# Five input tiles of the first out-projection strip are multiplied at the end of attention

**Profiler page.** How to read it: one execution, slowest core, us unless ns; L and a number is a source line. 1 busy time by engine, 2 the same in 40 slices (tenths; PEclk the granted TensorE clock), 3 DMA queues, 4 the chain that set the end, 5 groups by cost and what they waited for, 6 DMA issues and landing times. The chain is left out here.

```text
span 911.7 us, 14841 instructions; the slowest of 8 cores (907.1 to 911.7 us)
## 1 busy us (share of the span) xinstructions
PE 856.2 (94%) x5573; PEld 783.0 (86%) x5573; DVE 643.2 (71%) x1050; ACT 534.1 (59%) x897; POOL 171.2 (19%) x206
## 2 busy tenths in 40 slices
PE   5999999998989899899999999999998999999995
PEld 4878898997988889888899999999997898767774
DVE  3763543466988979898657575566676878889885
ACT  4652622427787797897455334433466655576774
POOL 1000000206575564633340000000010101100000
PEclk9999999998999999999999999999999999999998
DMA  8122323222000000010636577655431557289993
GB/s 243 62 78 70 116 78 96 76 81 65 1 9 1 2 9 1 1 47 1 194 130 208 166 243 228 187 156 160 127 99 42 184 191 231 80 237 313 321 316 122
DMA packets 44720, 113.40 MB, mean 124 GB/s; under 512 B 5716, under 2 KB 6648, under 8 KB 44640
## 3 DMA queue, kind: packets, MB, share of 16 engines
q1 hardware_dynamic: 43280, 110.52, 39.6%
q0 software_dynamic: 1072, 1.69, 0.8%
q10 hardware_dynamic: 288, 0.15, 0.1%
HBM read 111.83 MB, written 0.52 MB: 123 GB/s over the span
## 5 line engine op out<-in xcount | busy, mean ns | idle before, releaser
L147 PE MATMUL PS<-XH,WHI 128*128 128x512 f32 (+3 forms) x340 | 104.0, 343 | 4.3 <-DVE XL L2172 2.9
L3448 PE MATMUL PS<-XH,XL 128*128 128x296 f32 x472 | 105.8, 299 | 1.0 <-DVE XL L3396 0.9
L147 PE MATMUL PS<-XL,WHI 128*128 128x512 f32 (+3 forms) x340 | 101.7, 336 | 0.0
L147 PE MATMUL PS<-XH,WLO 128*128 128x512 f32 (+3 forms) x340 | 101.6, 336 | 0.0
L329 ACT CAST WHI<-W 128x1024 fp32r<-128x1024 f32 (+1 forms) x37 | 38.3, 1034 | 99.0 <-PE PS L147 70.5
L2927 DVE TENSOR_TENSOR rppr<-PS,rppr 128x384 fp32r<-128x384 f32 (+2 forms) x160 | 84.3, 558 | 13.3 <-ACT rppr L2712 12.7
L2712 ACT CAST rppr<-PS 128x384 fp32r<-128x384 f32 (+2 forms) x160 | 74.2, 485 | 27.6 <-PE PS L3061 25.7
L3448 PE MATMUL PS<-XL 128*128 128x296 f32 x280 | 83.7, 299 | 0.0
L2915 DVE TENSOR_REDUCE rnmr<-PS 128x1 f32<-128x640 f32 (+3 forms) x80 | 76.7, 959 | 8.1 <-PE PS L3050 7.2
L3448 PEld LDWEIGHTS PS<-XH,XL 128*128 128x128 f32 x472 | 78.9, 188 | 1.4 <-DVE XL L3396 1.2
L147 PEld LDWEIGHTS PS<-XH,WHI 128*128 128x128 f32 (+1 forms) x340 | 61.5, 187 | 10.9 <-DVE XL L2172 3.7
(11 more groups left out here) (532 smaller groups left out, 2297.1 us busy)
## 6 DMA issues: line engine op xcount, KB each, us to landing
lstridedr<-tail_w SPq DMA_DIRECT2D x69, 512.0 KB, 11.7
W<-w SPq DMA_DIRECT2D x20, 512.0 KB, 4.0
W<-nsa_in SPq DMA_DIRECT2D x17, 512.0 KB, 3.8
W<-sb_in SPq DMA_DIRECT2D x12, 512.0 KB, 5.1
mland2r<-w SPq DMA_DIRECT2D x10, 512.0 KB, 4.4
mland3r<-w SPq DMA_DIRECT2D x10, 512.0 KB, 4.4
mland4r<-w SPq DMA_DIRECT2D x10, 512.0 KB, 4.0
mland5r<-w SPq DMA_DIRECT2D x10, 512.0 KB, 3.8
```

Of the source, the lines that this page charges most:

```text
L147: last = nc.tensor.matmul(out[:, span.psum(part)], w[:, k, :], x[:, k, part], start=(k == 0 and w is whi and x is xh), stop=(k == n - 1 an ...
L3448: last = nc.tensor.matmul(bank(s), w, x[:, k, cols], start=(k == 0 and n_ == 0), stop=(k == depth(s) - 1 and n_ == 2))
```

**Starting point.**

| | us |
|---|---|
| median of 3 runs | 913.68 (913.41 to 976.45) |
| the profiled execution's own time | 913.25 |
| its span, slowest core (core 7) | 911.7 |
| spans of the 8 cores | 907.1 to 911.7 |
| mean granted TensorE clock of the cores | 0.989 to 0.996 |
| TensorE (PE) busy on core 7 | 856.2 (94%) |
| VectorE (DVE) busy | 643.2 (71%) |
| ScalarE (ACT) busy | 534.1 (59%) |
| last product of attention starts, from the span's start | 437.16 |
| first product of the middle stage starts | 437.83 |

**Task.**

```python
def _nsa_mixer(h, w_in, gate_b, cmp_pe, cmp_w1, cmp_w2, w_out, slopes):   # layer 0
    ...                              # scores, softmax and values of three branches, gated sum
    o = jnp.moveaxis(outs, 0, 1).reshape(b, s, d)
    return o @ w_out                 # the out-projection, 1024 x 1024

def reference(x, mix_norm_g, ...):
    for i in range(DEPTH):           # 2 layers: NSA, then stick-breaking
        a = _rmsnorm(h, mix_norm_g[i])
        ...
        h = h + mix
        h = h + _swiglu(_rmsnorm(h, ffn_norm_g[i]), ffn_w1[i], ffn_w3[i], ffn_w2[i])
    return _rmsnorm(h, final_norm_g)
```

**Change tried.** Strip 0's tiles 0, 1, 2, 4 and 5 are multiplied inside attention, one at each of the steps 81 to 85, ahead of that step's first turn or products, into the bank that strip 0 uses in the middle stage (one of the scores' banks, so the first of them waits for the last exponential). The middle stage takes up strip 0 with tile 6, goes on to strip 1's tiles 0, 1, 2, 4, 5 and 6, and then does tiles 3 and 7 of strip 0 and of strip 1. Strips 2 to 7 are as before.

```diff
--- before.py
+++ after.py
@@ -2510,6 +2510,8 @@
 }
 
 
+MIDDLE_BANKS = (1, 3, 5, 6, 0, 2)
+EARLY_TILES = (0, 1, 2, 4, 5)
 LAST_GROUP = (GROUPS - 1) * NU
 LAST_STEPS = {
     "act": {4: ("weights_high", 0), 6: ("weights_high", 1), 8: ("output_high", 0), 9: ("output_high", 1),
@@ -3099,6 +3101,17 @@
                 for name, *rest in extra_steps("pe", v):
                     steps[name](*rest)
 
+            def early_output_tile(n):
+                k = EARLY_TILES[n]
+                pe.wait_ge(outs_lo, n + 1)
+                if not n:
+                    pe.wait_ge(weights_lo, 1)
+                    pe.wait_ge(exped, TOTAL)
+                whi, wlo = (hand.weight(0, part, k) for part in range(2))
+                for i, (w, x) in enumerate(((whi, hand.o_hi), (whi, hand.o_lo), (wlo, hand.o_hi))):
+                    nc.tensor.matmul(m.PS[:, MIDDLE_BANKS[0], 0:LATE.cols], w, x[:, k, LATE.all],
+                                     start=(n == 0 and i == 0), stop=False)
+
             pe.sem_inc(comp_scored, 1)
             todo = []
             extra(-1)
@@ -3114,6 +3127,8 @@
                     turn(v - TURN_LAG, 0)
                     turn(v - TURN_LAG, 1)
                 for k in range(2):
+                    if k == 0 and 0 <= v - TOTAL - 1 < len(EARLY_TILES):
+                        early_output_tile(v - TOTAL - 1)
                     if 0 <= v - TURN_LAG < TOTAL and not first_of_segment:
                         turn(v - TURN_LAG, k)
                     if not busy:
@@ -3130,7 +3145,6 @@
                 extra(v)
 
 
-MIDDLE_BANKS = (1, 3, 5, 6, 0, 2)
 LANDINGS, SPLIT_SLOTS = 6, 4
 
 
@@ -3449,11 +3463,20 @@
                                             stop=(k == depth(s) - 1 and n_ == 2))
                 return last
 
-            for s in range(KT):
+            ready(0)
+            tile_products(0, 6, o_hi, o_lo)
+            ready(1)
+            for k in (0, 1, 2, 4, 5, 6):
+                tile_products(1, k, o_hi, o_lo)
+            for s in range(2):
+                for k in (3, 7):
+                    if not s:
+                        pe.wait_ge(ol, k // 4 + 1)
+                    last = tile_products(s, k, o_hi, o_lo)
+                last.then_inc(multiplied, 1)
+            for s in range(2, KT):
                 ready(s)
                 for k in (0, 1, 2, 4, 5, 6, 3, 7):
-                    if not s and k in (3, 7):
-                        pe.wait_ge(ol, k // 4 + 1)
                     last = tile_products(s, k, o_hi, o_lo)
                 last.then_inc(multiplied, 1)
             first_up = range(KT, KT + 3)
```

**Forecast.** It took attention's end as a latency chain and the middle stage as back-to-back TensorE products: 2.1 us moved plus 0.4 us pause filled less 0.75 us delay, 1.6 us kept, 913.7 - 1.6 = 912.1 us, range 910.8 to 913.6.

**After the run.** The kernel needs nearly the same time, 0.2% less.

| | before | changed |
|---|---|---|
| median, us | 914.04 (913.20 to 986.85, 15 runs) | 912.55 (911.28 to 978.85, 15 runs) |
| ratio to before, 95% interval | | 0.998 (0.9972 to 0.9988) |
| profiled execution, us | 913.25 | 912.14 |
| its span, slowest core | 911.7 (core 7) | 910.6 (core 3) |
| mean granted clock of the cores | 0.989 to 0.996 | 0.990 to 0.997 |

The account below looks back on a forecast made before the run.

Parts of the forecast that it names:

- The first two early tiles fit into pauses of attention's end: Attention's end: the first two early tiles, 0.41 us each, fall into pauses before the turns at 428.30 and 430.36.
- The third delays the last turns by 0.35 us: Attention's end: the third early tile precedes turns at 432.42 that had no pause, pushing last turns and copies about 0.35 us.
- the fourth fits into a pause: Attention's end: the fourth early tile falls into the pause before 435.04.
- the fifth costs 0.41 us: Attention's last products: the fifth early tile goes between them, where there is no pause, costing 0.41 us.
- The wait for the last tile shifts with attention's end: Middle stage: the chain giving the last output tile starts only after attention, so it ends about 0.75 us later.
- The pause before it shrinks by 0.41 us: Middle stage, before the last output tile: TensorE has 24 products to do, not 21, so its pause shrinks by 0.41 us.
- 9 products instead of 27 stand behind it, 2.5 us less: Middle stage, between that wait and strip 2: 18 fewer products at 0.141 us each, 2.5 us less.
- Strip 2 1.8 us earlier: Middle stage: strip 2 starts at about 443.7 instead of 445.47, so 1.8 us earlier.
- 1.6 us of it at the end, 912.1 us: Kernel's end: most of the gain arrives, 1.6 us kept, 913.7 - 1.6 = 912.1 us.
- The rival: Early tiles also disturb turns at 428.30 and 430.36, later transfer-paced stages give nothing back: about 914.5 us; no chance given.
- 2.1 us for the products moved: Middle stage: the 15 products that move into attention are worth about 2.1 us.
- 0.4 us of pause filled: Middle stage: filling part of TensorE's pause before the last output tile adds 0.4 us to the gain.

**Why the prediction was right.**

The early tiles are the five input tiles of strip 0 that are multiplied inside attention; strip 2 is the first strip of the middle stage whose products the change leaves as they were; the last output tile is tile 7.

The main cause of the measured 1.8 us: in the middle stage TensorE has 18 products fewer to do behind its wait for the last output tile, 9 instead of 27, and that wait ends only 0.77 us later than before. Strip 1's 18 products now stand ahead of the wait, in the place of the 15 that attention has taken over: 18 x 0.137 us less 0.77 us is 1.70 us. In the traces strip 2 starts 1.70 us earlier after attention's last score product (19.65 against 21.35 us), the middle stage's last product comes 1.71 us earlier, and the ratio of the totals, 0.998 (0.9972 to 0.9988), agrees.

Point by point:

- *The first two early tiles fit into pauses of attention's end.* Right. The turns behind them did not move by more than 0.01 us; the pauses of 0.37 us, in which TensorE had waited for VectorE to empty a bank, are gone.
- *The third delays the last turns by 0.35 us, the fourth fits into a pause, the fifth costs 0.41 us, together 0.75 us.* Right: 0.42 us at the turns, of which 0.36 us reached the last products, and 0.77 us at the end. With only three tiles multiplied early, each where there is a pause, attention ended where it had before (13.05 us after the last score product, before 13.04) and strip 2 started 0.48 us earlier than with all five. So the third and fifth cost more than they bring: each lengthens attention at full price, and in the middle stage their absence turned partly into a longer wait.
- *The wait for the last tile shifts with attention's end.* Right: the chain of copy, add and splits took 3.81 us from the stage's first product, before 3.83 us. The prediction took the chain whole, which was enough, as the change leaves it alone. Part of it is work for a later strip: tile 7's high part was done 0.84 us before VectorE, busy with strip 2's weights, took up its low part.
- *The pause before it shrinks by 0.41 us, and 9 products instead of 27 stand behind it, 2.5 us less.* Right: TensorE's idle time before that wait ended went from 0.69 to 0.27 us, the stretch from its end to strip 2 from 3.81 to 1.34 us.
- *Strip 2 1.8 us earlier, 1.6 us of it at the end, 912.1 us.* A little large in the first number and small in the second: it was 1.70 us, all of it kept to the end of the middle stage, and 912.55 us by the median, 1.5 us under that of before. The 0.2 us that was held back for the later stages had no row behind it, and up to the end of the middle stage none of it was lost. The 0.141 us a product, multiplied by 18, counted a little of the first one's start-up; the distance in a row is 0.137 us.
- *The rival, that the early tiles also disturb the turns in front of the third and the later stages give nothing back for an earlier start.* It falls: those turns did not move, and with the early products left out of the computation, strip 2 started 2.47 us earlier than before, the middle stage ended 2.46 us earlier and the kernel took 3.1 us less (1.9 to 4.3). Up to the middle stage's end that is all of it; behind that point a small part could be lost unseen.

What the prediction said less clearly is which half earns it. It booked 2.1 us for the products moved and 0.4 us of pause filled, less 0.75 us of delay. As a sum that holds, but the parts don't stand alone. With the middle stage's new order and no early tile, strip 2 started 0.95 us earlier and the kernel took 1.3 us less (0.4 to 2.1). With the five early tiles and the middle stage's old order the kernel was 2.1 us slower (1.3 to 2.9): attention still ended 0.77 us later, and the 15 products missing at the head of the middle stage only made TensorE wait longer for the same tile, since strip 1 stood behind that wait in the program. The new order makes room ahead of the wait; only then is work taken from there worth something.

The other part of that 2.1 us is the clock, and neither the prediction nor the expectation had it. In that kernel TensorE paused 0.39, 1.49 and up to 0.98 us, with three products between the pauses; on seven of eight cores the granted clock then fell to its lower level (0.52 on average over 7 us on one core, 1.2 GHz in the products' spacing), and strip 2 came 1.5 to 2.4 us later than on the core where it did not fall. The Trainium skill, "TensorE: Matmul & The Clock Gate", section "What's actually happening", names just these two levels and puts the lower one down to an array that has been idle. The trace agrees on the level, with 0.247 us a product; on the cause it shows the fall, in this stretch, only in the kernel with the longest pauses, but one core with the same pauses kept the full clock. The same page, section "Wait — 56ns, not 53.3ns?", spaces products at columns / 1.2 GHz in that state, which for 296 columns gives an estimate of 247 ns, as measured; at 2.4 GHz its rule gives an estimate of 126 ns, and here 137 ns was measured, which decides. In the kernel as changed the longest pause there is 0.42 us and the clock stayed at 1.00 on all cores.

**What to carry to other kernels.**

Before work is moved ahead of a stage boundary, look at what stands in program order behind the first wait after it: if an in-order engine waits there for a chain of other engines, work taken from before that wait buys nothing until other work is put in its place, and short bursts between long pauses can cost the clock as well, as on seven of the eight cores here. Move into a stage that runs at the pace of a chain of waits only as much as its pauses hold; here the two pieces without a pause cost 0.77 us together, and everything behind the stage's end moved with them. Three pieces brought strip 2 forward by 2.2 us, five by 1.7 us. When an engine waits for a chain on others, read what stands in that chain: here 0.84 us of its 3.8 us went by in work for a later strip. And to judge 1 to 2 us of 900, measure from an event that both kernels share just ahead of the change: here cores of one execution agreed to 0.05 us that way, while their spans were 4.6 us apart.

**What the hardware showed that was not expected.**

In the kernel with the five early tiles and the middle stage's old order the granted clock fell after pauses of no more than 1.49 us each, and not alike on all cores of one execution. Core 2 had brackets of 0.39, 1.49 and 0.97 us and kept 1.00; core 3, with 0.39 and 1.49 us, fell to half the clock at the first product behind the second pause. On core 7, below (L3462 are the middle stage's products), it fell in the middle of a row of products, after the third pause:

```profile
443.05 0.40 PE L3462 MATMUL PS<-mohir,hweights00r 128*128 128x296 f32 x1 [0.98 <-DVE molor L3370]
...
443.84 0.30 PE L3462 MATMUL PS<-mohir,hweights11r 128*128 128x296 f32 x1
443.98 0.37 PE L3462 MATMUL PS<-mohir,hweights10r 128*128 128x296 f32 x1
444.15 0.45 PE L3462 MATMUL PS<-molor,hweights10r 128*128 128x296 f32 x1
```

Why core 2 was spared is open; no run here tests it.
